# Output projections of a two-layer decoder: a seven-product group in their last two column blocks, with shares added to the stream by GpSimd's transfers

## The chip, the core and the metric

The kernel runs on one core of a Trainium2 chip. The metric is the device time of one execution in microseconds (us); lower is better. TensorE (PE in the profile) multiplies, VectorE (DVE) and ScalarE (ACT) work elementwise, GpSimd (POOL) here computes a few powers and issues adding transfers, SyncE (SP) issues the loads.

## The reference

A decoder trunk of two layers on 256 tokens of width 2048: layer A with differential attention, layer B with latent attention, each followed by a squared-ReLU MLP. The change touches the two products with `w_o` and the additions to the stream `x` around them.

```python
def diff_attention(h, w_qkv, lam_vecs, subln_g, w_o, cos, sin, layer_idx):
    ...
    return o.reshape(B, S, DA_HEADS * 2 * DA_HEAD_DIM) @ w_o      # (256 x 2048) @ (2048 x 2048)

def mla_attention(h, w_dq, q_norm_g, w_uq, w_o, k_nope, k_rope, v, cos, sin):
    ...
    return o.reshape(B, S, MLA_HEADS * V_DIM) @ w_o               # (256 x 2048) @ (2048 x 2048)

def sq_relu_mlp(h, w_up, w_down):
    return jnp.square(jax.nn.relu(h @ w_up)) @ w_down

def reference(...):
    for l in range(DEPTH):
        x = x + attention(rms_norm(x, norm_g[l]), ...)
        x = x + sq_relu_mlp(rms_norm(x, mlp_norm_g[l]), w_up[l], w_down[l])
    return rms_norm(x, final_norm_g)
```

## The kernel before

Every product is float32 by three passes: each operand is split in a high part (ScalarE, `fn(... Copy)`) and a low part (VectorE, `raw - whi`), and TensorE adds high x high, high x low and low x high. Activations stand in `opA` (normalised stream) and `opB` (attention output, or the MLP's hidden part), 16 chunks of 128 rows each with 256 tokens. A weight block is 2048 x 512 values; SyncE loads it in four quads of 1 MB into the four slots of `raw`, and ScalarE and VectorE turn it into eight halves (two chunks each) in the rings `whi` and `wlo`, which hold four halves. So ScalarE may make half h once TensorE has finished half h-4. `half_tok` (L617 to L619) multiplies one half: 2 chunks x 2 token tiles x 3 passes = 12 matmuls of 128x512 into the bank pair `acc[s]`; the pairs alternate from block to block.

An output projection is four such blocks, one for each 512 columns. After a block, `add_product` (L2135) adds the two banks to the stream `xs`, `x_turn` (L1778) transposes the new columns into `o_sb` by 32x32 squares, `x_move` (L1144, four transfers issued by ScalarE) brings them to `prob`, and `x_hi` (L1155, ScalarE) and `x_lo` (L1793, VectorE) write the high and low parts of four chunks of `opA`. These are the activations of the MLP's first up-product: its first block starts right after the projection, and TensorE waits in it for chunks 8 to 11 ahead of half 4 and for chunks 12 to 15 ahead of half 6 (`opA_ready`). `x_squares` (L1136, ScalarE) sums the squares for the norm.

The order of each engine is written out by hand. `body(b, asides)` makes halves 3 to 7 of block b and 0 to 2 of block b+1 and calls an aside after the half it is listed under. For the projection block j the asides are `x_move` of block j-1 after half 4 and `x_hi`/`x_lo` of block j-1 after half 7.

In the MLPs, groups of seven products stand in for eight (a scheme of Strassen's kind on a 2 x 2 partition: two column blocks, two token tiles, two pairs of chunks). `seven` on TensorE (L851 to L853) runs seven products (`FORMS`) of 2 chunks x 3 passes = 6 matmuls each, 42 in place of 48. VectorE forms four sums of weights (`w_sum` in `attn_both`, and in place in `raw`) and seven low parts, ScalarE seven high parts; the activations' sums are made by `form_sums`, `form_high` and `form_low`. Three of the products go to the banks of `acc`, four (`SHARED`) to the banks `side`. `copy_shared` (ScalarE, L1419) brings those to `junk` and `o_sb`, `combine` (VectorE, L2178) adds them up there in four steps, in the down-products `scale_shared` (ScalarE, L1426) scales them, and GpSimd adds `junk` and `o_sb` to the stream by two transfers of 512 KB with `accum_op=ALU.add` (`shared_sums_added`, L571).

Below, "block 2" and "block 3" are the third and fourth block of a projection (`b0 + 2`, `b0 + 3`), "up block" is the MLP's first block behind it.

Of the kernel before, what the change touches and what calls it, by code (L numbers as in the profile page):

```python
# [35 lines left out]
P = 128  # L36
# [57 lines left out]
def groups_of(l):  # L94

    made = [("up", l, 0, 1)]
# [8 lines left out]
DOWN_SHARE = {key: n for n, key in enumerate(key for key in SHARE if key[0] != "up" and key[2] < QUARTERS - 1)}  # L105
FORM_SETS = 2 + 2 * (QUARTERS - 1)
# [42 lines left out]
def trunk(nc, x, positions, a_w_qkv, a_lambda, a_w_o, w_dkv, w_ukv, b_w_dq, b_w_uq, b_w_o, w_up, w_down,  # L149
# [11 lines left out]
    with ExitStack() as ctx:  # L161
# [199 lines left out]
        last_added = sem("last_added")  # L361
        relu_done = sem("relu_done")
# [16 lines left out]
        def _(sp):  # L379
# [50 lines left out]
            with sp.Fori(0, JB) as j:  # L430
                whole(B_WO + j, W_O, NB * j)

            def mlp(l):
# [6 lines left out]
                def move_quads(q, j):  # L440
# [5 lines left out]
                    if j == JB - 1:  # L446
                        sp.wait_ge(form_step, 4 * (FORM_SETS * l + 2 * q + 1) + 4)
# [78 lines left out]
            with sp.Fori(0, JB) as j:  # L526
                whole(B_BWO + j, W_BO, NB * j)
# [12 lines left out]
        def _(pool):  # L540
# [36 lines left out]

            stream_scale(0)
            with pool.Fori(0, DA_PAIRS) as p:
                sub_norm(p)  # L580
            mlp_shared(0)
            stream_scale(2)
            for k in range(2):
                pool.wait_ge(lat_ms, k + 1)
                nc.gpsimd.tensor_tensor(lrs[:, k, :], lms[:, k, :], neg_half[:, 0:TT], ALU.pow).then_inc(lat_rs, 1)
            mlp_shared(1)
# [6 lines left out]
        def _(pe):  # L593
# [196 lines left out]
            def out_proj(b0, uses):  # L790

                for j in range(1, JB):
                    s = (j + 1) % 2
                    block_tok(b0 + j, s, uses[s] + j // 2, opB)

            out_proj(B_WO, U_WO)
# [25 lines left out]
            def mlp(l, v_in):  # L822
# [3 lines left out]
                def seven(group, b, hf0, buf, c0, made, uses, opens, closes):  # L826

                    act11, act12 = ([[buf[:, c0 + 2 * k + c, i, 0:P] for i in range(2)] for c in range(2)]
                                    for k in range(2))
                    act22 = [[buf[:, c0 + 2 + c, i, P:SEQ] for i in range(2)] for c in range(2)]  # L830
                    f5, f6, f7, f3 = ([[made[i][:, f, c, :] for i in range(2)] for c in range(2)] for f in range(4))
                    operand = {"B22": f3, "T1": f5, "B21": act12, "B11": act11, "T2": f6, "T3": f7, "T4": act22}
                    bank = {"B22": acc[0][:, 0, :], "T1": side[1], "B21": acc[1][:, 0, :], "B11": side[0], "T2": side[2],
                            "T3": side[3], "T4": acc[1][:, 1, :]}
                    for f in FORMS:
                        shares = f in SHARED
                        if f in IN_EXTRA:
                            e = extra_number(group, f)
                            pe.wait_ge(extra_lo_ready, e + 1)
                            hi, lo, place = extra_hi, extra_lo, 2 * (e % 2)  # L840
                        else:
                            hf = hf0 + IN_RING.index(f)
                            pe.wait_ge(lo_ready, 8 * b + hf + 1)
                            hi, lo, place = whi, wlo, 2 * (hf % 4)
                        first, last = opens and (shares or f == "B22" and uses is not None), f in closes
                        if opens and f == "B22" and uses is not None:
                            wait_bank(0, uses, 0)
                        for c in range(2):
# [1805 lines left out]
```

## Time and profile before

| | us |
|---|---|
| median of 3 runs (1980.28 to 1980.65) | 1980.34 |
| the profiled execution's own time | 1980.67 |
| its span, first to last instruction | 1977.9 |
| TensorE busy | 1968.6 |
| VectorE busy | 1649.0 |
| ScalarE busy | 1221.1 |
| GpSimd busy | 34.4 |

The granted clock of TensorE was 0.999 over the span. Busy times are sums over rows; a matmul's row is longer than the distance to the next one, since they overlap. Times of rows count from the start of the span.

### The profile page before, as it was taken

Reading aid. Unit: us, or ns where it says so; the run is one execution under the profiler, and the core shown is the slowest. Engines: PE = TensorE matmul, PEld = TensorE weight load, DVE = VectorE, ACT = ScalarE, POOL = GpSimd, SP = SyncE. Lnnn points to the kernel's source line nnn. Section 1 sums busy time; section 2 is a strip of 40 time slices with the busy share of each in tenths; the row PEclk is TensorE's granted clock in tenths of the full one; section 3 lists DMA queues with packets and bytes.
Section 4 is the critical chain, followed back from the end, with each engine's and each line's share of the span. In section 5 each row is a group of like instructions: output and inputs, shape, how many; then the busy total and the mean of one; then the engine's idle time right before and its main releaser. Section 6 shows DMA issues by size and latency. Waiting matters only on the chain.

```text
span 1977.9 us, 24520 instructions
## 1 busy us (share of the span) xinstructions
PE 1968.6 (100%) x9080; PEld 1641.7 (83%) x9080; DVE 1649.0 (83%) x2015; ACT 1221.1 (62%) x1563; POOL 34.4 (2%) x45
## 2 busy tenths in 40 slices
PE   9999999999999999999999999999999999999998
PEld 7888888888888888888888998888888888888887
DVE  7789996678988998898886787667998898898886
ACT  6555555557667566656656665556566666666663
POOL 0000000000000000000000000000000000000000
PEclk9999999999999999999999999999999999999999
DMA  8655546766787587677666554676587678658663
GB/s 306 214 171 188 175 167 204 225 199 216 224 243 232 189 243 234 218 231 225 224 213 213 146 152 143 229 222 223 194 231 234 224 228 241 207 205 256 216 233 118
DMA packets 269405, 418.23 MB, mean 211 GB/s; under 512 B 18800, under 2 KB 88816, under 8 KB 269296
## 3 DMA queue, kind: packets, MB, share of 16 engines
q1 hardware_dynamic: 254096, 396.87, 61.1%
q0 software_dynamic: 3456, 12.58, 3.4%
q10 hardware_dynamic: 11744, 7.34, 1.3%
q8 instruction: 66, 1.08, 0.2%
q14 instruction: 43, 0.35, 0.1%
HBM read 379.00 MB, written 2.10 MB: 193 GB/s over the span
## 4 chain that ended last, share of the span: by engine, by line
PE 97%; issue 2%; DVE 0%; ACT 0%; POOL 0%; POOLq 0%; DVEq 0%; ACTq 0%
PE acc L617 23%; PE acc L619 23%; PE acc L618 23%; PE side L852 3%; PE side L853 3%; PE side L851 3%; PE acc L851 2%; PE acc L853 2%; PE acc L852 2%; PE acc L637 2%; PE acc L638 2%; PE acc L639 2%; PE acc L966 1%; PE acc L967 1%; PE acc L968 1%
## 5 line engine op out<-in xcount | busy, mean ns | idle before, releaser
L1745 DVE TENSOR_TENSOR wlo<-raw,whi 128x1024 fp32r<-128x1024 f32 (+2 forms) x564 | 669.5, 1204 | 141.5 <-ACT whi L1113 139.9
L1113 ACT ACTIVATE whi<-raw 128x1024 fp32r<-128x1024 f32 (+2 forms) x564 | 579.2, 1046 | 331.1 <-PE acc L619 264.3
L617 PE MATMUL acc<-whi,opA 128*128 128x512 f32 (+2 forms) x1072 | 414.7, 387 | 0.0
L619 PE MATMUL acc<-whi,opA 128*128 128x512 f32 (+2 forms) x1072 | 413.9, 386 | 0.0
L618 PE MATMUL acc<-wlo,opA 128*128 128x512 f32 (+2 forms) x1072 | 413.8, 386 | 0.0
L617 PE MATMUL acc<-whi,opB 128*128 128x512 f32 x976 | 381.1, 390 | 0.0
L619 PE MATMUL acc<-whi,opB 128*128 128x512 f32 x976 | 380.0, 389 | 0.0
L618 PE MATMUL acc<-wlo,opB 128*128 128x512 f32 x976 | 379.8, 389 | 0.0
L619 PEld LDWEIGHTS acc<-whi,opA 128*128 128x128 f32 x1072 | 201.3, 188 | 40.2
L617 PEld LDWEIGHTS acc<-whi,opA 128*128 128x128 f32 x1072 | 201.3, 188 | 40.0
L618 PEld LDWEIGHTS acc<-wlo,opA 128*128 128x128 f32 x1072 | 201.3, 188 | 40.0
L619 PEld LDWEIGHTS acc<-whi,opB 128*128 128x128 f32 x976 | 183.2, 188 | 38.3
L617 PEld LDWEIGHTS acc<-whi,opB 128*128 128x128 f32 x976 | 183.2, 188 | 37.9 <-DVE wlo L1745 0.3
L618 PEld LDWEIGHTS acc<-wlo,opB 128*128 128x128 f32 x976 | 183.2, 188 | 37.8
L1449 ACT ACTIVATE whi<-raw 128x1024 fp32r<-128x1024 f32 x102 | 108.2, 1060 | 98.5 <-PE acc L619 59.8
L1445 ACT ACTIVATE extra_hi<-raw 128x1024 fp32r<-128x1024 f32 x68 | 71.7, 1054 | 115.3 <-PE side L853 115.3
L2257 DVE TENSOR_TENSOR wlo<-raw,whi 128x1024 fp32r<-128x1024 f32 x102 | 124.3, 1219 | 0.0
L2251 DVE TENSOR_TENSOR extra_lo<-raw,extra_hi 128x1024 fp32r<-128x1024 f32 x68 | 83.0, 1221 | 16.6 <-ACT extra_hi L1445 16.6
L2160 DVE STREAM_TRANSPOSE o_sb<-junk 128x1024 f32<-128x1024 f32 x32 | 39.8, 1243 | 45.1 <-ACT junk L1392 45.1
L637 PE MATMUL acc<-whi,opA 128*128 128x512 f32 x184 | 72.0, 391 | 0.2
L638 PE MATMUL acc<-wlo,opA 128*128 128x512 f32 x184 | 71.7, 390 | 0.0
L639 PE MATMUL acc<-whi,opA 128*128 128x512 f32 x184 | 71.6, 389 | 0.0
(382 smaller groups left out, 2733.9 us busy)
## 6 DMA issues: line engine op xcount, KB each, us to landing
raw<-in_w_up SPq DMA_DIRECT2D x128, 1024.0 KB, 5.9
raw<-in_w_down SPq DMA_DIRECT2D x128, 1024.0 KB, 5.1
raw<-in_a_w_qkv SPq DMA_DIRECT2D x44, 1024.0 KB, 5.1
prob<-o_sb SPq DMA_DIRECT2D x136, 128.0 KB, 2.6
raw<-in_a_w_o SPq DMA_DIRECT2D x16, 1024.0 KB, 5.1
raw<-in_b_w_o SPq DMA_DIRECT2D x16, 1024.0 KB, 5.1
raw<-in_w_ukv SPq DMA_DIRECT2D x32, 256.0 KB, 4.2
xs<-junk POOLq DMA_DIRECT2D x12, 512.0 KB, 5.3
```

The costliest lines, as they stand in the source:

```text
L617: mm(o, a_hi, w_hi, start=start, stop=False)
L618: mm(o, a_hi, w_lo, start=False, stop=False)
L619: done = mm(o, a_lo, w_hi, start=False, stop=last and c == chunks - 1)
L637: mm(o, a_hi, whi[:, place, :], start=start, stop=False)
L638: mm(o, a_hi, wlo[:, place, :], start=False, stop=False)
L639: done = mm(o, a_lo, whi[:, place, :], start=False, stop=end)
L851: mm(o, a_hi, hi[:, place + c, :], start=first and c == 0, stop=False)
L852: mm(o, a_hi, lo[:, place + c, :], start=False, stop=False)
L1113: done = fn(whi[:, place:place + ch, 0:n], raw[:, r, c0:c0 + ch, 0:n], ACT.Copy)
L1449: fn(whi[:, 2 * (hf % 4):2 * (hf % 4) + 2, :], source[f], ACT.Copy).then_inc(hi_ready, 1)
L1745: done = tt_(wlo[:, place:place + ch, 0:n], raw[:, r, c0:c0 + ch, 0:n], whi[:, place:place + ch, 0:n].bitcast(F32), ALU.subtract)
L2257: tt_(wlo[:, places, :], src, whi[:, places, :].bitcast(F32), ALU.subtract).then_inc(lo_ready, 1)
```

## The change

The projection's blocks 0 and 1 stay as they are. In blocks 2 and 3, one group of seven covers chunks 8 to 11 of both blocks. Order on TensorE: four plain halves of block 2 (chunks 0 to 7), the group, two plain halves that close block 2 (chunks 12 to 15), six plain halves of block 3. `out_proj` on each engine is written out anew; `seven`, `combine`, `form_sums`, `form_high`, `form_low` and `copy_shared` are moved out of `mlp` unchanged, and the counts of the semaphores are renumbered for one more group and one more set of forms in each layer.

```diff
@@ sync: order of the loads @@
-            with sp.Fori(0, JB) as j:
-                whole(B_WO + j, W_O, NB * j)
+            def out_proj(b0, w):
+                with sp.Fori(0, 2) as j:
+                    whole(b0 + j, w, NB * j)
+                for i, (j, r) in enumerate(((2, 0), (2, 1), (2, 2), (3, 2), (2, 3), (3, 0), (3, 1), (3, 3))):
+                    quad(b0 + 2 + i // 4, i % 4, w[:, 4 * r:4 * r + 4, NB * j:NB * j + NB], later=int(i == 6))
@@ gpsimd @@
+            def out_share_added(l, uses):
+                pool.wait_ge(drained[1], 2 * (uses[1] + 2))
+                pool.wait_ge(shared_sums, 4 * SHARE["out", l] + 4)
+                for t, both in enumerate((junk[:]..., o_sb[:]...)):
+                    pool.dma_start(xs[:, t, 2 * NB:4 * NB], both, accum_op=ALU.add).then_inc(out_added, 16)
@@ tensor @@
+            def out_proj(l, b0, uses):
+                block_tok(b0 + 1, 0, uses[0], opB)
+                b = b0 + 2
+                for hf in range(4):
+                    half_tok(b, hf, 1, chunks_of(opB, 2 * hf), first=hf == 0, uses=uses[1] + 1)
+                shares_free(SHARE["out", l])
+                pe.wait_ge(form_lo, FORM_SETS * l + 1)
+                seven(GROUP["out", l], b, 4, opB, 8, [forms[0][:, i] for i in range(2)], uses[0] + 1, True, SHARED)
+                for hf in range(2):
+                    half_tok(b + 1, hf, 1, chunks_of(opB, 12 + 2 * hf), last=hf == 1)
+                for hf in range(2, 8):
+                    half_tok(b + 1, hf, 0, chunks_of(opB, 2 * hf - 4 if hf < 6 else 2 * hf), first=hf == 2, last=hf == 7,
+                             uses=uses[0] + 1, starts=(False, True))
@@ scalar @@
+            def out_proj(l, b0, uses, v0, gain):
                 x_squares(v0, 1, uses[1] + 1)
+                body(b0 + 1, {4: lambda: x_move(v0), 6: lambda: form_high(forms[0][:, 0], FORM_SETS * l),
+                              7: lambda: x_hi(v0, gain)})
+                x_squares(v0 + 1, 0, uses[0] + 1)
+                b = b0 + 2
+                split(b, 3)
+                x_move(v0 + 1)
+                seven(GROUP["out", l], b, 4, (2, b), (3, b), {"T4": lambda: x_hi(v0 + 1, gain)})
+                for hf in range(4):
+                    split(b + 1, hf)
+                act.wait_ge(xsq, 2 * (v0 + 2))
+                copy_shared()
+                for hf in range(4, 8):
+                    split(b + 1, hf)
+                act.wait_ge(out_added, 32 * l + 32)
+                x_squares(v0 + 2, 1, uses[1] + 2)
+                split(b + 2, 0)
+                x_move(v0 + 2)
+                split(b + 2, 1)
+                split(b + 2, 2)
+                x_hi(v0 + 2, gain)
+                x_squares(v0 + 3, 0, uses[0] + 2)
@@ vector @@
+            def out_proj(l, b0, uses, v0, gain):
+                def out_form_sums():
+                    tt_(act_whole, opB[:, 8:12, 0, :].bitcast(F32), opB[:, 8:12, 1, :].bitcast(F32),
+                        ALU.add).then_inc(act_rebuilt, 1)
+                    dve.wait_ge(act_rebuilt, 2 * l + 1)
+                    form_sums(act_whole.rearrange("p f (a n) -> p f a n", n=32), FORM_SETS * l)
                 add_product(b0, 1, uses[1], slice(0, NB))
                 x_turn(v0, 1, 2 * (uses[1] + 1))
+                body(b0 + 1, {4: out_form_sums, 7: lambda: x_lo(v0, gain),
+                              8: lambda: form_low(down_form(0), FORM_SETS * l)})
+                add_product(b0 + 1, 0, uses[0], slice(NB, 2 * NB))
+                x_turn(v0 + 1, 0, 2 * (uses[0] + 1))
+                b = b0 + 2
+                seven(GROUP["out", l], b, 4, (2, b), (3, b), 8 * b + 3,
+                      {"first sum": lambda: split(b, 3), "T4": lambda: x_lo(v0 + 1, gain)})
+                for hf in range(4):
+                    split(b + 1, hf)
+                combine(SHARE["out", l], down_shared)
+                split(b + 1, 4)
+                dve.wait_ge(pe_halves, 8 * b + 10)
+                add_product(None, 1, uses[1] + 1, slice(2 * NB, 3 * NB))
+                split(b + 1, 5)
+                split(b + 1, 6)
+                split(b + 1, 7)
+                dve.wait_ge(out_added, 32 * l + 32)
+                x_turn(v0 + 2, 1, 2 * (uses[1] + 2))
+                split(b + 2, 0)
+                split(b + 2, 1)
+                split(b + 2, 2)
+                x_lo(v0 + 2, gain)
+                add_product(b + 1, 0, uses[0] + 1, slice(3 * NB, 4 * NB))
+                x_turn(v0 + 3, 0, 2 * (uses[0] + 2))
```

VectorE around the end of block 3 in layer A, before (`wlo<-raw,whi` are low parts of halves, `opA<-prob` is `x_lo`, `xs<-acc,xs` is `add_product`, `o_sb<-xs` is `x_turn`):

```order
L1745 TENSOR_TENSOR wlo<-raw,whi 128x1024 x3
L2135 TENSOR_TENSOR xs<-acc,xs 128x512 x2
L1778 STREAM_TRANSPOSE o_sb<-xs 128x4x4x32 x2
L1745 TENSOR_TENSOR wlo<-raw,whi 128x1024 x5
L1793 SCALAR_TENSOR_TENSOR opA<-prob,gains_x,opA 128x256 x4
L1745 TENSOR_TENSOR wlo<-raw,whi 128x1024 x3
L2135 TENSOR_TENSOR xs<-acc,xs 128x512 x2
L1778 STREAM_TRANSPOSE o_sb<-xs 128x4x4x32 x2
```

The same place now, from `combine` (`o_sb<-o_sb,junk` and the three rows behind it) to the transpose of block 3's columns:

```order
L2187 TENSOR_TENSOR o_sb<-o_sb,junk 128x512
L2187 TENSOR_TENSOR junk<-junk,o_sb 128x512
L2187 TENSOR_TENSOR o_sb<-o_sb 128x512
L2187 TENSOR_TENSOR o_sb<-junk,o_sb 128x512
L1786 TENSOR_TENSOR wlo<-raw,whi 128x1024
L2177 TENSOR_TENSOR xs<-acc,xs 128x512 x2
L1786 TENSOR_TENSOR wlo<-raw,whi 128x1024 x3
L1819 STREAM_TRANSPOSE o_sb<-xs 128x4x4x32 x2
L1786 TENSOR_TENSOR wlo<-raw,whi 128x1024 x3
L1834 SCALAR_TENSOR_TENSOR opA<-prob,gains_x,opA 128x256 x4
L2177 TENSOR_TENSOR xs<-acc,xs 128x512 x2
L1819 STREAM_TRANSPOSE o_sb<-xs 128x4x4x32 x2
```

The transpose of block 2's columns stood behind `add_product` of block 2 and ahead of all of block 3's halves from the fourth on. It now stands behind block 3's last low part, and the `x_lo` of those columns stands behind the up block's first three halves, directly ahead of `add_product` of block 3.

ScalarE at the same place before (`junk,xss<-xs` is `x_squares`, `prob<-o_sb` the four transfers of `x_move`, `opA<-prob` is `x_hi`):

```order
L1136 ACTIVATE junk,xss<-xs 128x512 x2
L1113 ACTIVATE whi<-raw 128x1024 x2
L1144 DMA prob<-o_sb 128x2x128 x4
L1113 ACTIVATE whi<-raw 128x1024 x3
L1155 ACTIVATE opA<-prob,gains_x 128x256 x4
L1113 ACTIVATE whi<-raw 128x1024 x3
```

ScalarE now, from block 3's first four halves on:

```order
L1137 ACTIVATE whi<-raw 128x1024 x4
L1392 ACTIVATE junk<-side 128x512 x2
L1392 ACTIVATE o_sb<-side 128x512 x2
L1137 ACTIVATE whi<-raw 128x1024 x4
L1160 ACTIVATE junk,xss<-xs 128x512 x2
L1137 ACTIVATE whi<-raw 128x1024
L1168 DMA prob<-o_sb 128x2x128 x4
L1137 ACTIVATE whi<-raw 128x1024 x2
L1179 ACTIVATE opA<-prob,gains_x 128x256 x4
L1160 ACTIVATE junk,xss<-xs 128x512 x2
```

The copies of the four shares are new; the squares, the move and `x_hi` of block 2's columns moved behind block 3's eighth high part, and `x_hi` stands directly ahead of block 3's squares.

## Rows read from the trace of the kernel before

**Rows 1.** The page: TensorE's busy time, and the chain that ended last.

```profile
PE 1968.6 (100%) x9080; PEld 1641.7 (83%) x9080; DVE 1649.0 (83%) x2015; ACT 1221.1 (62%) x1563; POOL 34.4 (2%) x45
...
PE 97%; issue 2%; DVE 0%; ACT 0%; POOL 0%; POOLq 0%; DVEq 0%; ACTq 0%
```

**Rows 2.** Waits of TensorE, longest first: who, for whom, us, times, longest.

```profile
PE side L670 <- DVE junk L1900: 1.1, 1, 1.1
```

**Rows 3.** Timeline of TensorE (start us, us): first matmuls of blocks, layer A.

```profile
336.38 0.39 PE L617 MATMUL acc<-whi,opB 128*128 128x512 f32 x1
...
358.14 0.39 PE L617 MATMUL acc<-whi,opB 128*128 128x512 f32 x1
...
379.90 0.39 PE L617 MATMUL acc<-whi,opA 128*128 128x512 f32 x1
...
396.22 0.39 PE L617 MATMUL acc<-whi,opA 128*128 128x512 f32 x1
```

**Rows 4.** Timeline of VectorE, same stretch; in brackets its idle time before.

```profile
336.58 1.29 DVE L2135 TENSOR_TENSOR xs<-acc,xs 128x512 f32<-128x512 f32 x2 [0.34 <-PE acc L619]
337.90 2.10 DVE L1778 STREAM_TRANSPOSE o_sb<-xs 128x512 f32<-128x512 f32 x2
...
380.10 1.29 DVE L2135 TENSOR_TENSOR xs<-acc,xs 128x512 f32<-128x512 f32 x2 [0.34 <-PE acc L619]
...
393.73 1.69 DVE L1793 SCALAR_TENSOR_TENSOR opA<-prob,gains_x,opA 128x256 fp32r<-128x256 f32 x4 [0.38 <-ACT opA L1155]
```

**Rows 5.** Timeline of ScalarE, same stretch.

```profile
360.31 2.00 ACT L1113 ACTIVATE whi<-raw 128x1024 fp32r<-128x1024 f32 x2
...
383.56 2.66 ACTq L1144 DMA_DIRECT2D prob<-o_sb  x4
...
393.19 1.72 ACT L1155 ACTIVATE opA<-prob,gains_x 128x256 fp32r<-128x256 f32 x4 [1.09 <-DMA prob<-o_sb]
```

**Rows 6.** Timelines of ScalarE and VectorE, shares copied and combined in an MLP.

```profile
499.58 1.06 ACT L1419 ACTIVATE junk<-side 128x512 f32<-128x512 f32 x2
500.53 1.09 ACT L1419 ACTIVATE o_sb<-side 128x512 f32<-128x512 f32 x2
...
519.93 1.22 DVE L2257 TENSOR_TENSOR wlo<-raw,whi 128x1024 fp32r<-128x1024 f32 x1
521.07 0.69 DVE L2178 TENSOR_TENSOR o_sb<-o_sb,junk 128x512 f32<-128x512 f32 x1
...
523.24 0.69 DVE L2178 TENSOR_TENSOR o_sb<-junk,o_sb 128x512 f32<-128x512 f32 x1
```

**Rows 7.** Timelines around GpSimd's adding transfers: what releases them, three pairs.

```profile
526.99 1.14 ACT L1426 ACTIVATE o_sb<-o_sb,rs 128x1024 f32<-128x1024 f32 x1
528.75 1.05 POOL L571 DMA_DIRECT2D xs<-junk  x1 [224.31 <-ACT o_sb L1426]
...
898.41 0.85 POOL L571 DMA_DIRECT2D xs<-junk  x1 [26.20 <-ACT o_sb L1426]
898.95 1.22 POOL L571 DMA_DIRECT2D xs<-o_sb  x1
...
898.82 1.23 DVE L2251 TENSOR_TENSOR extra_lo<-attn_both,extra_hi 128x1024 fp32r<-128x1024 f32 x1 [1.35 <-ACT extra_hi L1445]
...
1610.31 0.84 POOL L571 DMA_DIRECT2D xs<-junk  x1 [129.13 <-ACT o_sb L1426]
1610.85 1.19 POOL L571 DMA_DIRECT2D xs<-o_sb  x1
```

**Rows 8.** Issue to landing of L571, two pairs: at 898.4 and 1610.3.

```profile
DMA to landing us min/median/max: 4.5/5.5/6.5
...
DMA to landing us min/median/max: 5.5/8.7/11.9
```

**Rows 9.** Issue to landing of L1144: first move at 383.6, last two.

```profile
DMA to landing us min/median/max: 2.7/2.7/2.7
...
DMA to landing us min/median/max: 6.3/7.0/7.6
```

More of the change, by code:

```diff
@@ L94, in groups_of @@
 def groups_of(l):
-    made = [("up", l, 0, 1)]
+    made = [("out", l), ("up", l, 0, 1)]
     for q in range(QUARTERS - 1):
@@ L824, in mlp @@
                 u = U_MLP[l]
[L826 to L848, printed above, removed]
-                            o = bank[f]
-                            a_hi, a_lo = operand[f][c]
-                            mm(o, a_hi, hi[:, place + c, :], start=first and c == 0, stop=False)
-                            mm(o, a_hi, lo[:, place + c, :], start=False, stop=False)
-                            done = mm(o, a_lo, hi[:, place + c, :], start=False, stop=last and c == 1)
-                        done.then_inc(pe_extra if f in IN_EXTRA else pe_halves, 1)
-                def shares_free(share):
-                    if share:
-                        pe.wait_ge(shared_copied, 4 * share)
                 def pair(q, uses):
@@ new lines, in copy_shared, with seven @@
+            def copy_shared():
+                for k in range(4):
+                    fn(down_shared[k], side[k], ACT.Copy).then_inc(shared_copied, 1)
+            def seven(group, b, hf0, own, other, between):
+                (o, o_loads), (t, t_loads) = own, other
+                source = {"B11": raw[:, o, 0:2, :], "B21": raw[:, o, 2:4, :], "B22": raw[:, t, 2:4, :],
+                          "T1": w_sum, "T2": raw[:, t, 2:4, :], "T3": raw[:, t, 0:2, :], "T4": w_sum}
+                for f in FORMS:
+                    if f in SUMS:
+                        act.wait_ge(w_summed, 4 * group + SUMS[f])
+                    elif f == "B22":
+                        act.wait_ge(raw_ready[t], 16 * t_loads + 16)
+                    else:
+                        act.wait_ge(raw_ready[o], 16 * o_loads + 16)
+                    if f in IN_EXTRA:
+                        e = extra_number(group, f)
+                        if e >= 2:
+                            act.wait_ge(pe_extra, e - 1)
+                        place = 2 * (e % 2)
+                        fn(extra_hi[:, place:place + 2, :], source[f], ACT.Copy).then_inc(extra_hi_ready, 1)
+                    else:
+                        hf = hf0 + IN_RING.index(f)
+                        act.wait_ge(pe_halves, 8 * b + hf - 3)
+                        fn(whi[:, 2 * (hf % 4):2 * (hf % 4) + 2, :], source[f], ACT.Copy).then_inc(hi_ready, 1)
+                    if f in between:
+                        between[f]()
```

265 lines of the change are left out of this document (130 added, 135 removed).

## The prediction, made before the changed kernel ran

> **What bounds the kernel now.** I read the page first: TensorE is busy for 1968.6 of 1977.9 us, and the chain that ended last is 97% TensorE [rows 1]. Then its waits: the longest is 1.1 us, at the very start [rows 2]. So TensorE runs from end to end without a pause, and only two things can move the time: how many matmuls there are, and a new pause. The boundaries of the blocks give the pitch: 336.38, 358.14 and 379.90 are 21.76 us apart [rows 3], so a half of 12 matmuls takes 2.72 us and a matmul 0.227 us.
>
> The second view is the timelines of VectorE and ScalarE around the end of a projection, to see how much cover its trailing work has. Block 3 ends at 379.90. Its `add_product` starts at 380.10, and its last `x_lo` ends at 393.73 + 1.69 = 395.42 [rows 4]. TensorE begins the up block's half 6, which needs those chunks, at 396.22 [rows 3]. From `add_product` to the last chunk are **15.3 us**, against 16.1 us of TensorE's work: a cover of 0.8 us. This is the tightest place near the change, and the change works on what precedes it.
>
> **The products.** The group takes 42 matmuls for 48, in each of two layers: 12 fewer, 12 x 0.227 = **2.7 us** less, all of it on the path, since TensorE bounds. Nothing else on TensorE is removed.
>
> **The group's own supply.** I count from the start of block 2 (336.38 is zero). TensorE reaches the group at 4 x 2.72 = 10.9, ends it at 10.9 + 42 x 0.227 = 20.4, block 3 at 20.4 + 8 x 2.72 = 42.2, and without a pause the up block's half 6 would begin at 58.5 (59.8 before). VectorE's low parts and sums come every 1.14 us (519.93 to 521.07) [rows 6], ScalarE's high parts every 0.95 us (two in 2.00 with the tail) [rows 5]. VectorE is free for the group at 3.55 (336.58, then the transpose of 2.10) [rows 4]. It has four sums, one plain low part and seven low parts to make, 12 x 1.14 = 13.7, loses some 0.6 where ScalarE first issues the four moves (2.66 us, [rows 5]), and then makes `x_lo` of block 1, 1.6: it comes to block 3's first low part at 19.3 and has it at 20.5. TensorE wants it at 20.4. So the ring of four halves covers the group, with nothing left over: 0 to 0.2 us of pause. The sums of the activations (a 128x1024 addition, four small ones and a low part, under 5 us on VectorE) lie in block 1, where VectorE has 2.72 us for each low part of 1.14; at nothing, unless they were to exceed the 8 x 1.58 = 12.6 us of slack, from which the usual 5.1 us of addition, transpose and `x_lo` also come.
>
> **The share's way to the stream.** After the group ends at 20.5 ScalarE makes one high part (1.0) and four copies (1.06 + 1.09 for the four with tails [rows 6]), to about 23.7. `combine` takes four steps at 0.72 (521.07 to 523.24 is three of them [rows 6]), 2.9, to 26.8. One low part, 1.1, then `add_product` of block 2, 1.3: 29.2. GpSimd issues 0.6 after its release (526.99 + 1.14 = 528.13 to 528.75 [rows 7]): 29.8. From the first issue to both shares landed the trace has, at its shortest, 898.41 to 898.95 + 6.5 = 905.45: **7.0 us**; at its longest 1610.31 to 1610.85 + 11.9: **12.4 us** [rows 7, 8]. The short one fell beside an idle 1.35 us of VectorE [rows 7]; in the long one VectorE ran without a gap. In the new place VectorE has block 3's last three low parts and, from about 34 on, nothing. That is nearer to the short rows, but two weight loads are under way. I take 8.5: the share is in the stream at **38.3**.
>
> **What is queued behind it.** Both ScalarE and VectorE wait there, ahead of all of the up block's halves. Squares (1.3) and a high part on ScalarE run beside the transpose (2.1) on VectorE; the up block's first low part is ready near 41.9, and TensorE wants it at 42.2. That is covered by 0.3. The moves are issued at 40.6. Before, the four moves took from 383.56 to 393.1, 9.5 us (the last, issued about 385.5, landed 7.6 us later, and `x_hi` waited for it to 393.19 [rows 5, 9]), because a weight load went beside them; the first, in an empty queue, took 2.7 us [rows 9]. Issued over 1.95 us and taking 2.7 or so each they would need 4.7. At 40.6 the loads of the last slots are nearly through and the next one waits for the up block's second low part, so I take 4.8, between ends of 4.7 and 9.5: landed at 45.4. `x_hi` and `x_lo` then take 393.19 to 395.42 = 2.2 us [rows 4, 5]: 47.7.
>
> Only now comes `add_product` of block 3, which before ran as soon as TensorE closed the block. Without the wait it would start at 42.4; it starts at **47.7**. The chain behind it is the old one, 15.3 us, and was not shortened: last chunk at 63.0, TensorE's half 6 at 63.2. Before it was at 59.8. So each layer loses **63.2 - 59.8 = 3.4 us** net, with the 1.36 already in it; the pause itself is 4.7. About half of it should be seen earlier, at the up block's half 3, since its low part stands behind the transpose: 47.7 + 3.3 + 1.2 = 52.2, where TensorE wants it at 42.2 + 8.2 = 50.3.
>
> **The sum.** Two layers: 2 x 3.4 = +6.8 us. The second projection is the same code with the same rows around it, so I price it the same. Against the profiled execution 1980.67 + 6.8 = 1987.5; that execution lies 0.33 over the median, so the forecast of a median is **1987.1**.
>
> **A rule weighed.** The row of the short landing lies beside a gap of VectorE, the long one beside none [rows 7, 8]. The Trainium skill, SBUF — State Buffer, section "Who interferes with whom", says that a VectorE tensor_tensor holds only the shared read interface and that descriptor generation by GpSimd needs the write interface (marked as inferred), so that such operations don't hold up its transfers. All of VectorE's work there is of that kind; by the page every pair would take the short time. The pair of 12.4 us speaks against it, unless the loads alone made it slow.
>
> **The rivals.**
> 1. *The cover holds* (the other side). The price of the wait is 0 if `add_product` of block 3 starts no later than 15.3 + 0.2 before 58.5, at 43.0; that needs the share landed at 33.6, 3.8 us after its issue, or the moves and `x_hi` of block 2 to be free. None of the twelve pairs in the trace landed in under 7.0. It would give 1980.34 - 2.7 = 1977.6. A milder form, a chain of moves at the end that is 1.5 us shorter, leaves 1984.
> 2. *The adding transfers are slow*, 12.4 us as in the long pair: another 3.9 in each layer, 1987.1 + 7.8 = 1994.9. For it: weight loads of 1 MB run beside them; against it: VectorE is mostly idle.
> 3. *The moves of block 2's columns meet a load*, 9.5 in place of 4.8: 4.7 more in each layer, 1996.5. Against it: the load behind them is released by a low part that comes later.
> 4. *VectorE never delays the transfers*: every pair takes 7.0, 1.5 less in each layer, 1984.1. The page named above would have it so.
> That the change doesn't do what it says is no rival: the built program has 12 matmuls fewer, and the waits stand as in the code.
>
> **How the numbers follow.** Chances: forecast 0.55, slow transfers 0.18, moves beside a load 0.07, always-short transfers 0.08, cover holds or nearly (up to 1984.2) 0.12. Range: from 1981.5, short transfers with a shorter last move, to 1996, which takes in the slow transfers; what is left out is a kept cover at the one end and slow transfers and slow moves together (2004) at the other. A measurement can tell about 0.2%, 4.0 us, from no change. Faster by more than that would need over 4.0 us, and only 2.7 can be won: 0.02. Within 0.2% (1976.4 to 1984.3): the kept cover, half of the always-short case and the low edge of the forecast, 0.20. Slower: 0.78.
>
> **What would show it.** Right: TensorE's waits have new rows at the up block's half 3 (about 2 us) and at the first matmul behind half 5 (about 2.5 us) in both layers, 12 matmuls fewer, `add_product` of block 3 starting some 5 us after TensorE closed the block, and the wait on the adding transfers on VectorE's and ScalarE's side around 38. Wrong: no wait of TensorE behind either projection, or one inside the group or at block 3's first half of more than 0.5 us, which would make the supply of the group and not the share's way the cause; or landings outside 7 to 12.4 us.

## The result, and the profile after

| | before | after |
|---|---|---|
| median of 6 runs each, side by side | 1980.47 us (1979.70 to 1981.27) | 1995.57 us (1994.58 to 1997.18) |
| ratio, 95% interval | | 1.0077 [1.0066, 1.0088] |
| profiled execution, its span | 1980.67 us, 1977.9 | 1997.18 us, 1995.2 |
| matmuls | 9080 | 9068 |

The kernel became slower by **15.1 us**. The prediction was 1987.1 us, so the sign was right, and the time lies 8.5 us over the point and just inside the range's upper end. The two profiled executions differ by 16.5 us (spans by 17.3), because the changed kernel's one lies 1.6 us over its median.

I read the page first. Below are TensorE's busy time and the chain that ended last, after the change.

```profile
PE 1973.3 (99%) x9068; PEld 1642.6 (82%) x9068; DVE 1675.4 (84%) x2049; ACT 1228.9 (62%) x1579; POOL 37.8 (2%) x49
...
PE 90%; DVE 3%; issue 3%; DMA 2%; ACT 1%; ACTq 1%; POOL 0%; POOLq 0%; DVEq 0%
```

Against [rows 1] the 12 matmuls are gone, but TensorE is no longer busy for all of the span, and the chain that ended last now leaves TensorE for 10% of its length (3% before). TensorE's waits, longest first, show where; [rows 2] held one row of 1.1 us.

```profile
PE acc L632 <- issue: 6.6, 2, 3.6
PE acc L632 <- DVE opA L1834: 4.3, 2, 2.1
PE acc L632 <- DVE wlo L1786: 1.6, 2, 0.8
PE side L685 <- DVE junk L1941: 1.1, 1, 1.1
```

The first three rows are new, two waits in each, one for each layer: together 12.5 us. The timeline of TensorE places them (start us, us, in brackets the idle time before and what ended it). This is layer A; block 2 begins the stretch.

```profile
336.62 0.39 PE L632 MATMUL acc<-whi,opB 128*128 128x512 f32 x1
...
378.88 0.39 PE L634 MATMUL acc<-whi,opB 128*128 128x512 f32 x1
382.89 0.47 PE L632 MATMUL acc<-whi,opA 128*128 128x512 f32 x1 [3.62 <-issue]
383.19 0.59 PE L633 MATMUL acc<-wlo,opA 128*128 128x512 f32 x1
383.58 0.63 PE L634 MATMUL acc<-whi,opA 128*128 128x512 f32 x1
384.01 0.63 PE L632 MATMUL acc<-whi,opA 128*128 128x512 f32 x1
...
393.73 0.47 PE L632 MATMUL acc<-whi,opA 128*128 128x512 f32 x1 [0.83 <-DVE wlo L1786]
...
404.30 0.50 PE L632 MATMUL acc<-whi,opA 128*128 128x512 f32 x1 [2.12 <-DVE opA L1834]
```

No pause lies inside the group or block 3. The three pauses are ahead of the up block's half 0 (3.62), half 3 (0.83) and half 6 (2.12). From the start of block 2 to half 6 are 404.30 - 336.62 = 67.68 us, where [rows 3] have 59.84: **7.8 us** in layer A. In layer B the same stretch takes 67.06 us (1257.82 to 1324.88), 7.2 more.

What TensorE waited for stands in GpSimd's, VectorE's and ScalarE's timelines of the same stretch. GpSimd:

```profile
366.06 1.05 POOL L589 DMA_DIRECT2D xs<-junk  x1 [61.38 <-DVE xs L2177]
366.79 1.22 POOL L589 DMA_DIRECT2D xs<-o_sb  x1
...
1287.34 0.88 POOL L589 DMA_DIRECT2D xs<-junk  x1 [176.41 <-DVE xs L2177]
```

VectorE:

```profile
369.58 1.23 DVE L1786 TENSOR_TENSOR wlo<-raw,whi 128x1024 fp32r<-128x1024 f32 x1 [1.50 <-ACT whi L1137]
379.24 2.08 DVE L1819 STREAM_TRANSPOSE o_sb<-xs 128x512 f32<-128x512 f32 x2 [8.44 <-DMA xs<-o_sb]
381.56 1.23 DVE L1786 TENSOR_TENSOR wlo<-raw,whi 128x1024 fp32r<-128x1024 f32 x1 [0.23 <-ACT whi L1137]
...
389.06 1.28 DVE L2177 TENSOR_TENSOR xs<-acc,xs 128x512 f32<-128x512 f32 x2
...
402.57 1.68 DVE L1834 SCALAR_TENSOR_TENSOR opA<-prob,gains_x,opA 128x256 fp32r<-128x256 f32 x4 [2.70 <-ACT opA L1179]
...
1299.81 2.08 DVE L1819 STREAM_TRANSPOSE o_sb<-xs 128x512 f32<-128x512 f32 x2 [7.81 <-DMA xs<-o_sb]
```

ScalarE:

```profile
381.36 2.65 ACTq L1168 DMA_DIRECT2D prob<-o_sb  x4
...
386.02 1.69 ACT L1179 ACTIVATE opA<-prob,gains_x 128x256 fp32r<-128x256 f32 x4
...
392.51 2.66 ACTq L1168 DMA_DIRECT2D prob<-o_sb  x4
...
402.03 1.71 ACT L1179 ACTIVATE opA<-prob,gains_x 128x256 fp32r<-128x256 f32 x4 [3.79 <-DMA prob<-o_sb]
```

The shares are issued at 366.06 and the transpose that needs both starts at 379.24, after 8.44 us in which VectorE did nothing. In layer B it is 1287.34 to 1299.81. From issue to landing (least, median, most, in us) of the pair of layer A and that of layer B:

```profile
DMA to landing us min/median/max: 6.0/9.2/12.4
...
DMA to landing us min/median/max: 5.7/8.8/11.9
```

The second one, issued 0.7 and 0.6 us after the first, lands last: both are there 366.79 + 12.4 - 366.06 = **13.1** and **12.5 us** after the first issue. I had taken 8.5. The moves of block 2's columns, issued at 381.36, let `x_hi` start at 386.02 (4.7 us), and `add_product` of block 3 follows at 389.06. The moves of block 3's columns take 392.51 to 402.03, 9.5 us, as before [rows 5].

### The profile page after: what moved, and what is told of

Same layout as the page of the kernel before. It is cut to its first block, busy times and chain, and to the rows that moved or that the text cites. A ratio compares the mean times of both kernels' runs of the same rounds, so it can differ in the third digit from the quotient of the medians.

```text
span 1995.2 us, 24516 instructions
## 1 busy us (share of the span) xinstructions
PE 1973.3 (99%) x9068; PEld 1642.6 (82%) x9068; DVE 1675.4 (84%) x2049; ACT 1228.9 (62%) x1579; POOL 37.8 (2%) x49
## 4 chain that ended last, share of the span: by engine, by line
PE 90%; DVE 3%; issue 3%; DMA 2%; ACT 1%; ACTq 1%; POOL 0%; POOLq 0%; DVEq 0%
PE acc L632 21%; PE acc L634 21%; PE acc L633 21%; PE side L831 3%; PE side L832 3%; PE side L830 3%; PE acc L830 2%; PE acc L832 2%; PE acc L831 2%; PE acc L652 2%; PE acc L654 2%; PE acc L653 2%; DMA xs<-o_sb 1%; DVE wlo L1786 1%; DMA prob<-o_sb 1%
## 5 line engine op out<-in xcount | busy, mean ns | idle before, releaser
L1137 ACT ACTIVATE whi<-raw 128x1024 fp32r<-128x1024 f32 x556 | 569.2, 1044 | 310.9 <-PE acc L634 228.4
L1786 DVE TENSOR_TENSOR wlo<-raw,whi 128x1024 fp32r<-128x1024 f32 x556 | 659.2, 1205 | 110.4 <-ACT whi L1137 109.0
L632 PE MATMUL acc<-whi,opA 128*128 128x512 f32 (+2 forms) x1072 | 417.4, 389 | 12.5 <-issue 6.6
L632 PE MATMUL acc<-whi,opB 128*128 128x512 f32 x944 | 369.0, 391 | 0.0
L634 PE MATMUL acc<-whi,opB 128*128 128x512 f32 x944 | 367.8, 390 | 0.0
L633 PE MATMUL acc<-wlo,opB 128*128 128x512 f32 x944 | 367.5, 389 | 0.0
L632 PEld LDWEIGHTS acc<-whi,opB 128*128 128x128 f32 x944 | 177.3, 188 | 37.2 <-DVE wlo L1786 0.8
L634 PEld LDWEIGHTS acc<-whi,opB 128*128 128x128 f32 x944 | 177.2, 188 | 37.0
L633 PEld LDWEIGHTS acc<-wlo,opB 128*128 128x128 f32 x944 | 177.3, 188 | 36.3
L1415 ACT ACTIVATE whi<-raw 128x1024 fp32r<-128x1024 f32 x108 | 114.4, 1059 | 107.0 <-PE acc L634 66.4
L1411 ACT ACTIVATE extra_hi<-raw 128x1024 fp32r<-128x1024 f32 x72 | 75.8, 1052 | 118.7 <-PE side L832 118.7
L2219 DVE TENSOR_TENSOR wlo<-raw,whi 128x1024 fp32r<-128x1024 f32 x108 | 131.9, 1221 | 1.0 <-ACT whi L1415 1.0
L2213 DVE TENSOR_TENSOR extra_lo<-raw,extra_hi 128x1024 fp32r<-128x1024 f32 x72 | 88.0, 1223 | 16.7 <-ACT extra_hi L1411 16.7
```

Source lines behind the costliest of these rows:

```text
L632: mm(o, a_hi, w_hi, start=start, stop=False)
L633: mm(o, a_hi, w_lo, start=False, stop=False)
L634: done = mm(o, a_lo, w_hi, start=False, stop=last and c == chunks - 1)
L1137: done = fn(whi[:, place:place + ch, 0:n], raw[:, r, c0:c0 + ch, 0:n], ACT.Copy)
L1415: fn(whi[:, 2 * (hf % 4):2 * (hf % 4) + 2, :], source[f], ACT.Copy).then_inc(hi_ready, 1)
L1786: done = tt_(wlo[:, place:place + ch, 0:n], raw[:, r, c0:c0 + ch, 0:n], whi[:, place:place + ch, 0:n].bitcast(F32), ALU.subtract)
```

## The experiments

All times are medians beside the kernel before on the same chip, which was at 1980.27 to 1980.42 us. Four questions: was it the adding transfers; what made them slow; what do the moves cost; and does the fallen clock, seen below, matter.

**1. VectorE adds the shares itself**, two additions of 1.2 us, in the place where GpSimd issued.

```diff
-            out_share_added(0, U_WO)
+                dve.wait_ge(shared_sums, 4 * SHARE["out", l] + 4)
+                dve.wait_ge(drained[1], 2 * (uses[1] + 2))
+                for t, both in enumerate((junk[:]..., o_sb[:]...)):
+                    tt_(xs[:, t, 2 * NB:4 * NB], both, xs[:, t, 2 * NB:4 * NB], ALU.add).then_inc(out_added, 1)
```

> Edit: VectorE adds the two shares to the stream by two 128x1024 additions (1.14 us each) right behind add_product of block 2, in place of GpSimd's transfers; everything else as changed. Theory (the share's way by GpSimd, 12.5 to 13.1 us from issue to both landed, is the loss): the share is in the stream some 2.4 us behind add_product, about 368 in layer A where it was 379.2. What is left is the move of block 2's columns, issued about 373.5 and beside a load issued at 371: 4.7 to 9.5 us. By the walk of the prediction 0.8 us gained to 3.2 us lost in each layer against the kernel before: 1979 to 1987, and the pause ahead of the up block's first half (3.6 and 3.0 us) gone. Rival (the group itself, with its sums and copies in this place, is what costs): the pauses stay and the time is above 1990.

Measured: 1986.45 us, 1.0025 [1.0013, 1.0038]; 9.1 of the 15.1 us are back. The transpose starts at 371.99 in place of 379.24. But the moves behind it, which had taken 4.7 us, now take 8.0, as ScalarE's timeline shows:

```profile
374.09 4.28 ACTq L1166 DMA_DIRECT2D prob<-o_sb  x4
382.09 1.71 ACT L1177 ACTIVATE opA<-prob,gains_x 128x256 fp32r<-128x256 f32 x4 [1.61 <-DMA prob<-o_sb]
```

So the wait on the adding transfers was the largest part. Counted from the start of block 2 (337.07 here, 336.62 in the changed kernel) the transpose came 7.7 us sooner, but `add_product` of block 3 (384.24) only 5.3: issued sooner, the moves took 3.3 us longer. A weight load had been issued at 372.2, under 2 us ahead of them; runs 6, 8 and 10 test whether that is the reason.

**2. The same transfers, the loads out of their way.** SyncE holds the up block's loads of slots 2 and 3 until both shares have landed.

```diff
-                with sp.Fori(0, 2) as j:
-                    up(0, j)
+                for r in range(4):
+                    if r == 2:
+                        sp.wait_ge(out_added, 32 * l + 32)
+                    quad(B_MLP[l], r, W_UP[l][:, 4 * r:4 * r + 4, 0:NB])
+                up(0, 1)
```

> Edit: SyncE holds the loads of the up block's slots 2 and 3 until both shares have landed; they were issued 0.9 and 4.9 us behind the first adding transfer. VectorE's and GpSimd's work is untouched. Theory (the loads go through the DMA engines between the first and the second share): both shares land 7.0 to 7.7 us after the first issue, not 13, the first half's pause goes, and each layer loses 2.1 to 2.8 us instead of 7.8: 1984.5 to 1986. Rival (GpSimd's second transfer is slow by itself, or VectorE slows it): still 12 to 13 us and 1995; the held loads then come late and it is slower still.

Measured: 1988.52 us, 1.0041 [1.0027, 1.0055], 7.1 us less than the changed kernel but 2.5 more than the upper end of what was expected. GpSimd's and VectorE's work there is the same, and the pair lands in 366.78 + 6.4 - 366.05 = **7.1 us**, where it had been 13.1:

```profile
DMA to landing us min/median/max: 4.7/5.6/6.4
```

The view of the DMA queues, in windows of 1 us, shows why (q0 carries the adding transfers, q1 the weight loads; packets, MB, share of 16 engines). With the loads held, 371 to 372 and 372 to 373:

```profile
q0 software_dynamic: 49, 0.20, 100.9%
...
q0 software_dynamic: 48, 0.13, 68.3%
```

In the changed kernel, 369 to 370, 371 to 372, 373 to 374 and 375 to 376:

```profile
q0 software_dynamic: 41, 0.17, 126.6%
...
q1 hardware_dynamic: 115, 0.24, 81.8%
q0 software_dynamic: 17, 0.00, 4.3%
...
q1 hardware_dynamic: 144, 0.29, 91.6%
q0 software_dynamic: 1, 0.00, 2.0%
...
q0 software_dynamic: 43, 0.18, 87.9%
q1 hardware_dynamic: 42, 0.07, 20.7%
```

In the changed kernel SyncE issued a load 0.25 us after GpSimd began the second share's issue:

```profile
367.04 0.37 SPq L386 DMA_DIRECT2D raw<-in_w_up  x1
```

Up to 370 the two kernels look alike. Then this load takes the engines almost alone from 371 to 374, and the second share moves nearly nothing there. With the load held, the second share runs in just that stretch. The time won was partly lost again: released when the shares landed, the two held loads met the moves (375.38 to 384.37, 9.0 us), and TensorE now waits for the low part behind them (3.8 us at the longest).

The Trainium skill, DMA: Bandwidth & Descriptors, section "Queues, rings and completion order", says that each DMA engine takes turns among the queues that have work, packet by packet. If both had packets waiting, they would by that share 371 to 374; the windows show 2.0 to 4.3% for the one against 81.8 and 91.6% for the other. Whether the second share's packets were there and passed over, or came to be there only later because of the load, these windows don't tell.

**3. No share at all.** Neither the transfers nor the waits for them: the shares are missing from the output.

```diff
-            out_share_added(0, U_WO)
-                dve.wait_ge(out_added, 32 * l + 32)
```

> Edit: the shares are not added to the stream at all (neither transfers nor waits on them; the products' shared parts are missing from the output), all else as changed: the price of the wait by its absence. Theory: no pause ahead of the up block; 12 matmuls less give 1977.8, to which at most the move of block 2's columns beside a load adds up to 3.2 us a layer: 1977.5 to 1984. It should be equal to or up to 2 us faster than VectorE adding the shares. Rival (the group's supply costs): above 1990.

Measured: 1980.5 us, 0.9997 [0.9987, 1.0007], the time of the kernel before. So 15.1 us hang on the share's way to the stream, and even a free share brings no gain: TensorE still pauses once for 1.5 us, where no pause ahead of the up block and at most 2 us less than run 1 had been expected (it is 6.0 less). `add_product` of block 3 stands in VectorE's order behind the moves of block 2 and `x_lo`; the moves took 6.8 us (373.29 to 380.13), and it came at 382.27, 45.2 behind the start of block 2 (337.07), where the prediction has 42.4 without a wait.

**4. One share.** Only the first adding transfer, waits to match.

```diff
-                for t, both in enumerate((junk[:]..., o_sb[:]...)):
-                    pool.dma_start(xs[:, t, 2 * NB:4 * NB], both, accum_op=ALU.add).then_inc(out_added, 16)
+                pool.dma_start(xs[:, 0, 2 * NB:4 * NB], junk[:]..., accum_op=ALU.add).then_inc(out_added, 16)
```

> Edit: only the first of the two adding transfers is issued, and the waits ask for that one (the second token tile's share is missing from the output). Theory: it lands 5.7 to 6.0 us after its issue as the first one did, so the share is there 6.5 to 7 us earlier, and by the walk each layer loses 0.8 to 1.1 us against the kernel before: 1982 to 1983. If the time instead stays within 3 us of 1995.6, the length of the way isn't what costs.

Measured: 1984.47 us, 1.0019 [1.0009, 1.0028]. Issued at 366.03, it lets the transpose start at 372.00, 6.0 us later, as the first of the pair did in the changed kernel. So the first transfer takes 6.0 us with or without the second one behind it, and 11.1 of the 15.1 us go with the second one. The moves, issued at 374.13, took 7.5 us, and the time is 1.5 us over what was expected.

**5. VectorE adds, and the turn comes earlier.** Run 1, with the transpose right behind the additions and the high and low parts of block 2's columns one half earlier.

```diff
                 dve.wait_ge(out_added, 2 * l + 2)
                 x_turn(v0 + 2, 1, 2 * (uses[1] + 2))
+                split(b + 1, 6)
+                split(b + 1, 7)
                 split(b + 2, 0)
                 split(b + 2, 1)
-                split(b + 2, 2)
                 x_lo(v0 + 2, gain)
+                split(b + 2, 2)
```

> Edit on e1_vector_adds: the transpose of block 2's columns stands right behind VectorE's two additions of the shares (ahead of block 3's last two low parts), x_hi and x_lo of those columns one half earlier. Theory (what e1 lost more than e3 is that the transpose waits behind block 3's last low part and the moves then meet a load): the transpose starts near 369.8, not 372.0, the moves are issued near 371.9, ahead of the load released by block 3's last low part, and land by 376.6 to 381.4. add_product of block 3 starts as soon as TensorE closes the block or at most 4 us late: 1977.8 to 1983, and faster than e1 by 3 to 8 us. If the move still takes 9 us and it stays at 1986, the place of the transpose is not what e1 pays for.

Measured: 1983.47 us (1980.48 to 1987.02), 1.0014 [1.0005, 1.0024], 3.0 us better than run 1, at the weak end of what was expected, and with the widest spread of all. The moves are issued at 373.31. Block 2 begins at 338.61 in this execution, so that is 34.7 us behind it, 2.3 earlier than in run 1, and they take 8.0 us again.

**6. Run 5 with the loads kept off the moves.** SyncE holds slot 3 until block 2's columns are moved, and the next block's slot 1 until block 3's are.

```diff
-                with sp.Fori(0, 2) as j:
-                    up(0, j)
+                v_in = (V_WO, V_BWO)[l]
+                for j in range(2):
+                    for r in range(4):
+                        if (j, r) == (0, 3):
+                            sp.wait_ge(x_moves, 64 * (v_in + 2 - JB) + 64)
+                        if (j, r) == (1, 1):
+                            sp.wait_ge(x_moves, 64 * (v_in + 3 - JB) + 64)
+                        quad(B_MLP[l] + j, r, W_UP[l][:, 4 * r:4 * r + 4, NB * j:NB * j + NB])
```

> Edit on e5_vector_early: SyncE holds the up block's load of slot 3 until block 2's columns have been moved, and the next block's load of slot 1 until block 3's columns have been moved. Theory (a weight load beside the four moves makes them take 9 us in place of 4.7): both groups of moves take 4.7 to 5 us, the last chunk is ready some 4 us earlier than TensorE asks for it, no pause is left behind either projection, and the 12 matmuls less show in full: 1977.8, plus or minus 0.5. Rival (moves are slow for another reason, or the held loads come late): moves of 8 us or more, or new pauses at the halves that read slot 3 or slot 1; 1981 or more.

Measured: **1978.28 us**, 0.999 [0.9981, 1.0]. No pause is left behind either projection. The interval ends at no change, but the trace shows the gain where it arises. These are the first matmuls of block 2, in layer B before, and in layers A and B in this run:

```profile
1249.57 0.39 PE L617 MATMUL acc<-whi,opB 128*128 128x512 f32 x1
...
338.79 0.39 PE L636 MATMUL acc<-whi,opB 128*128 128x512 f32 x1
...
1250.96 0.39 PE L636 MATMUL acc<-whi,opB 128*128 128x512 f32 x1
```

From layer A's block 2 to layer B's are 912.2 us, where the kernel before has 1249.57 - 336.38 = 913.2, and from there to the end of the span (1978.4; 1977.9 before) 727.4 for 728.3. So the two layers together need 2.0 us less, of the 2.7 that the 12 matmuls take; where the other 0.7 goes isn't shown. The total of this one execution hides it: block 2 of layer A begins 2.4 us later than before, behind waits of 2.2 us that lie in layer A's first products (run 9 shows their row).

**7. The first pause filled.** Behind each first pause of the changed kernel the granted clock had fallen. Windows of TensorE's timeline show it (window, its length, then busy us and instructions of TensorE, its weight loads, VectorE, ScalarE and GpSimd, then PEclk, the granted clock as a share of 2.4 GHz, DMA share, GB/s):

```profile
376.00:380.00 4.00, 3.27 (x15) 2.38 (x13) 0.76 (x1) 0.76 (x3) 0.00 (x0) 1.00 0.96 304
...
384.00:388.00 4.00, 4.00 (x14) 3.17 (x13) 2.80 (x4) 3.60 (x6) 0.00 (x0) 0.67 0.37 91
388.00:392.00 4.00, 4.00 (x19) 3.34 (x18) 3.96 (x7) 2.22 (x6) 0.00 (x0) 1.00 0.77 246
...
1324.00:1328.00 4.00, 3.12 (x8) 2.51 (x9) 3.47 (x8) 2.20 (x3) 0.00 (x0) 0.66 0.49 187
```

In the timeline above the matmuls from 383.58 on are 0.43 us apart in place of 0.227: the 1.2 GHz level. So I put 15 useless matmuls (some 3.4 us) into the pause:

```diff
+                pe.wait_ge(shared_copied, 4 * SHARE["out", l] + 4)
+                for _ in range(15):
+                    mm(side[2], opB[:, 0, 0, 0:P], opB[:, 0, :, :].rearrange("p i t -> p (i t)"), start=True, stop=True)
```

> Edit on the changed kernel: 15 matmuls of 128x512 without a use, 3.4 us, stand between block 3 and the up block, where TensorE paused 3.6 and 3.0 us and its granted clock then fell to 0.60 to 0.67 in a stretch of 4 us. Theory (the pauses are the loss; while the clock is low TensorE is early for the chunk that it waits for at half 6 anyway): the clock stays near 1.00 there, the time falls by 0 to 1.5 us against the changed kernel: 1994 to 1995.6. Rival (the fallen clock is a good part of the loss of 15 us): 1991 or less.

Measured: 1997.58 us, 1.009 [1.0073, 1.0107]. The clock stays up there:

```profile
384.00:388.00 4.00, 3.27 (x15) 2.40 (x14) 3.11 (x5) 3.40 (x6) 0.00 (x0) 1.00 0.40 83
...
1324.00:1328.00 4.00, 3.45 (x9) 2.77 (x10) 3.47 (x8) 1.88 (x2) 0.00 (x0) 0.64 0.44 170
```

and the time is not less. TensorE then waits for the low parts (4.3 us in four waits, 1.6 in two before): while it ran slowly it lost what it would have waited anyway. That the time is 2.0 us over the changed kernel's, where 0 to 1.5 less had been expected, nothing here explains (four executions, 1995.4 to 2000.0). The fall behind the last pause of layer B, at 1325, has nothing behind it that would absorb it, and this run left it in place.

**8. The change as it is, with the loads moved.** GpSimd's transfers stay; SyncE holds slots 2 and 3 until block 2's columns are moved, and the next slot 1 until block 3's are.

```diff
+                        if (j, r) == (0, 2):
+                            sp.wait_ge(x_moves, 64 * (v_in + 2 - JB) + 64)
+                        if (j, r) == (1, 1):
+                            sp.wait_ge(x_moves, 64 * (v_in + 3 - JB) + 64)
```

> Edit on the changed kernel, with GpSimd's transfers kept: SyncE holds the up block's loads of slots 2 and 3 until block 2's columns have been moved (so until both shares have landed too), and the next block's load of slot 1 until block 3's columns have been moved. Theory: shares 7.1 us from the first issue as in e2, moves 4.7 and 4.7 us, so the wait for GpSimd's transfers is nearly covered: 0.3 us gained in each layer against the kernel before, 1979.9; up to 1984 if the load of slot 2, which now lands near 386, comes late for half 4. Rival (the wait for GpSimd's transfers costs by itself even at its shortest): 1986 or more.

Measured: 1981.97 us, 1.0008 [0.9999, 1.0018]. ScalarE's timeline:

```profile
373.03 0.64 ACT L1166 ACTIVATE junk<-xs 128x512 f32<-128x512 f32 x1 [3.76 <-DMA xs<-o_sb]
...
375.17 2.66 ACTq L1174 DMA_DIRECT2D prob<-o_sb  x4
379.84 1.70 ACT L1185 ACTIVATE opA<-prob,gains_x 128x256 fp32r<-128x256 f32 x4
```

The shares land by 373.03 and the moves take 4.7 us, both at once short for the first time. **13.6 of the 15.1 us are gone** with nothing changed but when a few weight loads may start. From block 2 to half 6 layer A now takes 59.5 us (59.8 before), layer B 61.4: one pause of over 1 us is left, of 1.9 us in layer B, where the last moves still took 9.3 us (1298.85 to 1308.11).

**9. Run 6 again**, on another occasion, since its interval ended at 1.

> The same kernel as e6_early_held (VectorE adds both shares, x_turn and the low parts come earlier, the two weight loads are held behind the moves), on another occasion, since its interval there ended at 1. Theory (every pause of TensorE behind both projections is gone, so the 12 matmuls less show in the time): 1978.3, 1.5 to 2.7 us less than the kernel before, no wait of TensorE of over 0.5 us behind either projection. Rival (the gain was chance, the removed products are paid for elsewhere): within 0.5 us of the kernel before.

Measured: 1978.81 us, 0.9991 [0.9982, 1.0], 1.5 us less than the kernel before. TensorE's waits:

```profile
PE acc L656 <- DVE wlo L1790: 2.1, 2, 1.5
PE side L689 <- DVE junk L1945: 1.1, 1, 1.1
```

L656 belongs to `two_halves`, which runs between 22 and 291 us in this execution, in layer A's first products; there is no wait behind the projections. The stretches of run 6 take 912.2 and 727.3 us here. The waits of L656 are new against the kernel before, and stand in the profiled executions of runs 5, 6 and 9 (2.1 to 2.2 us); whether the change causes them isn't shown. Both occasions agree: 1.5 to 2.0 us less by the medians, at the edge of what these runs can tell from nothing, and 2.0 us in the traces of both.

**10. The kernel before with one load held**, the next block's slot 1 until block 3's columns are moved.

```diff
+                        if (j, r) == (1, 1):
+                            sp.wait_ge(x_moves, 64 * (v_in + 3 - JB) + 64)
```

> The kernel before with one edit: SyncE holds the second load into slot 1 of the ring in the MLP's second block until block 3's columns are moved. Theory (a load beside the moves is what makes them 9.5 us; TensorE bounds from end to end, so moves that land sooner move nothing): four moves in 4.6 to 6.7 us in place of 9.5, time within 0.5 us of the kernel before. Rival (the gain of e6_early_held over the kernel before is owed to its held loads, and not to the 12 matmuls): 1978 to 1979, as e6_early_held.

Measured: 1980.29 us, 1.0001 [0.9992, 1.001]. The four moves of block 3's columns, which had landed after 2.7 to 7.6 us each:

```profile
DMA to landing us min/median/max: 2.6/2.6/2.7
```

So the load was all that made them slow, and where TensorE bounds that is worth nothing. The gain of runs 6 and 9 is not owed to this held load; their other one, of slot 3, was not tried on the kernel before.

## Why the prediction was right or wrong

In us from the start of block 2 in layer A (336.38 before, 336.62 after):

| step | forecast | measured |
|---|---|---|
| GpSimd issues | 29.8 | 29.4 |
| both shares landed | 38.3 | 42.6 |
| moves of block 2 issued; taking | 40.6; 4.8 | 44.7; 4.7 |
| `add_product` of block 3 | 47.7 | 52.4 |
| up block's half 6 on TensorE | 63.2 | 67.7 |

**Right.** 12 matmuls fewer; no pause inside the group, so its own supply cost 0; the way to GpSimd's issue within 0.4; the moves of block 2's columns; `add_product` of block 3 held up by the wait; the chain of 15.3 behind it (389.06 to 404.30 is 15.2). The mechanism that I gave for the loss is the one that happened. Its size is not: the loss in each layer was put at 3.4 us and was 7.8 and 7.2, and the time lies in the range because the range took in rival 2. By the prediction's own signs the landings, at 13.1 and 12.5 outside 7 to 12.4 us, count as wrong. Three of its sums are off by 0.1 to 0.2 us without effect: VectorE comes to block 3's first low part at 19.4, `combine` ends at 26.6, and `x_lo` of block 2's columns at 47.6.

**The term that was mis-sized** is the landing of the adding transfers: "weight loads are under way. I take 8.5". It was 13.1 and 12.5, 4.6 and 4.0 too little. That is rival 2, slow adding transfers, whose 1994.9 is 0.7 from the median. I had given it 0.18, against it that VectorE would be mostly idle. Runs 2 and 8 show why this argument fell: VectorE was idle for 8.44 us and the pair took 13.1, and with the loads held and the same work of VectorE ahead of it, 7.1. It is the load that passes between the two shares. The two rows of the trace that I weighed, 7.0 and 12.4 [rows 7, 8], differed in the loads beside them too, and I read off the gap of VectorE.

The trace of before could have told more. Seven of its twelve pairs are issued within 0.8 us of each other, as in the new place:

| first issue | next weight load, behind the second issue | both landed after |
|---|---|---|
| 528.75 | 0.15 | 11.8 |
| 697.11 | 0.39 | 12.0 |
| 1441.99 | 0.24 | 12.3 |
| 1610.31 | 0.38 | 12.4 |
| 898.41 | 6.80 | 7.0 |
| 1643.27 | 6.72 | 7.6 |
| 1811.62 | 6.79 | 7.5 |

SyncE's loads behind the first and the fifth of them:

```profile
529.63 11.72 SPq L385 DMA_DIRECT2D raw<-in_w_up  x3
...
905.75 0.37 SPq L385 DMA_DIRECT2D raw<-in_w_up  x1
```

There are two groups and nothing between 7.6 and 11.8, so a term of 8.5 stood for no pair. All three short pairs also lie beside VectorE's gap of 1.35 us and the long ones beside none, so these rows alone can't tell the two causes apart; the runs that moved only the loads do. In the changed kernel the next load came 0.25 us behind the second share.

The Trainium skill, SBUF — State Buffer, section "Who interferes with whom", has VectorE's two-input additions not hold up GpSimd's transfers (marked as inferred); runs 2 and 8 agree with it (7.1 and 373.03 - 365.78 = 7.2), and the changed kernel shows that this does not make every pair short. Rival 4, which gave 1984.1 on that ground, failed for the reason that the prediction named: the loads alone can do it.

**Also missed.** The pause ahead of the up block's half 0. I had costed the first low part behind the transpose at nothing, "covered by 0.3"; with the landing 4.3 later the cover was gone and TensorE paused 3.6 and 3.0 us there. It adds nothing to the sum, since half 6 is late either way (404.30 follows from `add_product`), but it moved the pauses: forecast 2 at half 3 and 2.5 at half 6, measured 0.8 and 2.1.

**Unforeseen: the clock.** In layer B it was down behind the last pause too (0.66 in 1324 to 1328). Up to half 6 that layer lost 7.2 us, but what follows is late by more: GpSimd's first transfer in the next MLP moved from 1441.99 to 1459.19, 17.20 us, and `add_product` of layer B's block 1 from 1249.77 to 1258.02, 8.25 us, which leaves 8.95 between them. The 1.7 us beyond 7.2 are my estimate of what the slow matmuls cost there; no run took this fall away alone.

**The sum again**, with the measured terms: 2 x 3.4 + 4.6 + 4.0 + 1.7 = 17.1, against 17.3 between the two spans.

Rival 3, moves of block 2's columns beside a load, did not happen in the changed kernel, where the late landing had let the loads pass (the last, issued at 371.0, landed 10.4 us later, as the moves were issued); it did in runs 1 to 5 (8.0, 9.0, 6.8, 7.5 and 8.0 us), wherever the turn came earlier or the loads later. Rival 1, a kept cover at 1977.6, is what runs 6 and 9 come to, at 1978.28 and 1978.81, once VectorE adds the shares and the loads are out of the way of the moves.

**Open**: why a load issued 0.25 us behind the second share runs ahead of it; how much of the gain of run 8 is owed to each of its holds, since they weren't tried apart; and why run 7 is slower than the changed kernel.

## What to carry to other kernels

A small transfer on a path that sets the time is priced by what runs beside it, so look up the queues of each long and short row of its kind before choosing between them, and not only the engines. Where a trace has the same transfer at 7 and at 12 us, list all rows of its kind with what was issued just behind them, and take the group that the new place belongs to, not a value between the groups. Or have the large loads wait: a weight load that has slack can be held by its issuing engine, at no cost in run 10. What it is released upon matters, as run 2 shows, where the held loads met the next small transfers. And a wait put ahead of work that was free of it moves everything queued behind, here one `add_product` by 10 us and with it a chain of 15.

## What the runs showed of the hardware

- A pair of adding transfers of 512 KB each, issued within 0.8 us, took 7.0 to 7.6 us where the next weight load was issued over 6 us behind it or held, and 11.8 to 13.1 where one was issued within 0.4 us behind it. The first of the pair took 4.7 us with the load held (run 2) and 5.7 and 6.0 without (changed kernel); the second took the rest (6.4 against 11.9 and 12.4).
- Four moves of 128 KB within the chip's memory took 4.6 to 4.7 us with no load of 1 MB issued shortly before or among them (run 10, changed kernel), and up to 9.5 us with one (run 10's one edit is the difference between 9.5 and 4.6).
- After pauses of TensorE of 3.6 and 3.0 us the granted clock fell to the 1.2 GHz level for some 3 us; after those of 2.1 us it fell in layer B and not in layer A. Keeping the clock up behind the two first pauses (run 7) brought no time back: TensorE then waited 2.7 us longer for low parts.
